# The last LayerNorm of a decoder step: PSUM released after a tile's statistics, the scaling on ScalarE, weight and bias one tile later on VectorE

### What is the reference?

```python
def layer_norm(x, g, b, eps=LN_EPS):
    xf = x.astype(F32)
    mu = jnp.mean(xf, axis=-1, keepdims=True)
    var = jnp.mean(jnp.square(xf - mu), axis=-1, keepdims=True)
    return ((xf - mu) * lax.rsqrt(var + eps) * g.astype(F32) + b.astype(F32)).astype(x.dtype)
...
    k = k * (1.0 + (a - 1.0) * k_a)
...
    def step(S, inp):
        r_t, w_t, k_t, v_t, kk_t, a_t = inp
        sa = jnp.einsum('bhvk,bhk->bhv', S, -kk_t)
        S = S * w_t[:, :, None, :] + sa[..., None] * (kk_t * a_t)[:, :, None, :] + v_t[..., None] * k_t[:, :, None, :]
        return S, jnp.einsum('bhvk,bhk->bhv', S, r_t)
...
    return out @ w_out, S_fin.astype(wkv0.dtype), x[:, -1], v_first
...
            x = layer_norm(ALPHA * x + out, ln_g[l], ln_b[l])
```

### Which lines change?

VectorE's work on a tile is split in two. `measure` forms the sums and the statistics and also the negative mean; `scaled` applies weight and bias, and is called for the tile before, behind the state operations of the present tile and ahead of its `measure`. GpSimd multiplies the negative mean by the power's result (`off`). ScalarE computes `y * rstd + off` in its new `normalise`, called for tile t-3 at the head of tile t's turn, and for the last three tiles after the loop, one of them behind the copy of the sample rows' partial sums. TensorE waits for `var_d` in place of `y_d`. In the state update, the four VectorE operations that form `k * (1 + (a - 1) * k_a)` become two.

```diff
--- before.py
+++ after.py
@@ -1310,6 +1310,8 @@
         gam, bet = sb("gam", [P, D]), sb("bet", [P, D])
         st, mv = sb("st", [P, 2, 6]), sb("mv", [P, 2])
         veps, nhalf, rstd = sb("veps", [P, 2]), sb("nhalf", [P, 1]), sb("rstd", [P, 2])
+        nmean, off = sb("nmean", [P, 2]), sb("off", [P, 2])
+        off_d, norm_d = sem("off_d"), sem("norm_d")
         ps_t = [c.enter_context(nc.psum_tensor(f"co_pst{i}", [P, AW], F32)) for i in range(4)]
         ps_m = [c.enter_context(nc.psum_tensor(f"co_psm{i}", [P, D], F32)) for i in range(2)]
         g_in = sem("g_in")
@@ -1392,7 +1394,7 @@
                     done += 1
                 pe.wait_ge(turned, at["x", t] + 2)
                 if t >= 2:
-                    pe.wait_ge(y_d, t - 1)
+                    pe.wait_ge(var_d, t - 1)
                 for hf in range(2):
                     if t == NT:
                         for kd in range(KD):
@@ -1411,10 +1413,17 @@
 
         @block.scalar
         def _(act):
+            def normalise(t):
+                m, k = rows(t), t % 2
+                act.wait_ge(off_d, t + 1)
+                nc.scalar.activation(y[0:m, k], y[0:m, k], ACT.Identity, scale=rstd[0:m, k:k + 1], bias=off[0:m, k:k + 1]).then_inc(norm_d, 1)
+
             for i, (kind, t) in enumerate(turns):
                 m = rows(t)
                 if kind == "x":
                     side.scalar(act, t)
+                    if t >= 3:
+                        normalise(t - 3)
                 for hf in range(2):
                     n = 2 * i + hf
                     act.wait_ge(tr, n + 1)
@@ -1425,8 +1434,11 @@
                         act.wait_ge(mm, t - 1)
                     nc.scalar.copy(srcT[:, t % 2, hf * 4:hf * 4 + 4, 0:m],
                                    ps_t[n % 4][:].rearrange("p (j n) -> p j n", j=4)[:, :, 0:m]).then_inc(turned, 1)
+            normalise(NT - 2)
             act.wait_ge(mm, NT + 1)
             nc.scalar.copy(part[:], ps_m[NT % 2][:]).then_inc(part_d, 1)
+            normalise(NT - 1)
+            normalise(NT)
 
         @block.gpsimd
         def _(pool):
@@ -1437,15 +1449,17 @@
                 side.gpsimd(pool, t)
                 pool.wait_ge(var_d, t + 1)
                 nc.gpsimd.tensor_tensor(rstd[0:m, k:k + 1], veps[0:m, k:k + 1], nhalf[0:m], ALU.pow).then_inc(rstd_d, 1)
+                pool.wait_ge(rstd_d, t + 1)
+                nc.gpsimd.tensor_tensor(off[0:m, k:k + 1], nmean[0:m, k:k + 1], rstd[0:m, k:k + 1], ALU.mult).then_inc(off_d, 1)
 
         @block.vector
         def _(dve):
             link = Chain(dve, link_v)
             total = [0, 0]
             nc.vector.tensor_reduce(sel[:], ident[:].rearrange("p (q r) -> p r q", q=4)[:, 0:DB], AX.X, ALU.add).then_inc(sel_d, 1)
-            for t in tiles:
+
+            def measure(t):
                 m, k = rows(t), t % 2
-                side.vector(dve, t)
                 if t == 0:
                     dve.wait_ge(g_in, 32)
                 dve.wait_ge(sum_mm, 1) if t == NT else dve.wait_ge(mm, t + 1)
@@ -1458,12 +1472,23 @@
                     link(nc.vector.scalar_tensor_tensor(y[0:m, k, cs], res[0:m, t, cs], ALPHA, ps_t[hf][0:m] if t == NT else ps_m[k][0:m, cs], ALU.mult, ALU.add))
                     link(nc.vector.bn_stats(st[0:m, hf], y[0:m, k, cs]))
                 link(nc.vector.bn_aggr(mv[0:m], st[0:m].rearrange("p a b -> p (a b)")))
+                link(nc.vector.tensor_scalar(nmean[0:m, k:k + 1], mv[0:m, 0:1], -1.0, None, ALU.mult))
                 nc.vector.tensor_scalar(veps[0:m, k:k + 1], mv[0:m, 1:2], LN_EPS, None, ALU.add).then_inc(var_d, 1)
-                dve.wait_ge(rstd_d, t + 1)
-                link(nc.vector.tensor_scalar(y[0:m, k], y[0:m, k], mv[0:m, 0:1], rstd[0:m, k:k + 1], ALU.subtract, ALU.mult))
+                dve.wait_ge(var_d, t + 1)
+
+            def scaled(t):
+                m, k = rows(t), t % 2
+                dve.wait_ge(norm_d, t + 1)
                 link(nc.vector.tensor_tensor(y[0:m, k], y[0:m, k], gam[0:m], ALU.mult))
                 nc.vector.tensor_tensor(y[0:m, k], y[0:m, k], bet[0:m], ALU.add).then_inc(y_d, 1)
                 dve.wait_ge(y_d, t + 1)
+
+            for t in tiles:
+                side.vector(dve, t)
+                if t:
+                    scaled(t - 1)
+                measure(t)
+            scaled(NT)
 
 
 JR, JW, JK, JV, JA, JG = range(6)
@@ -2773,10 +2798,8 @@
             link = self.link
             dve.wait_ge(self.c_in, 16 * self.NPAR)
             dve.wait_ge(self.vec_in, 80)
-            link(nc.vector.tensor_scalar(t[:], a_, 1.0, None, ALU.subtract))
-            link(nc.vector.tensor_tensor(t[:], t[:], ka, ALU.mult))
-            link(nc.vector.tensor_scalar(t[:], t[:], 1.0, None, ALU.add))
-            nc.vector.tensor_tensor(k2[:], k_, t[:], ALU.mult).then_inc(self.k2_d, 1)
+            link(nc.vector.scalar_tensor_tensor(t[:], a_, -1.0, ka, ALU.add, ALU.mult))
+            nc.vector.scalar_tensor_tensor(k2[:], t[:], 1.0, k_, ALU.add, ALU.mult).then_inc(self.k2_d, 1)
             dve.wait_ge(self.k2_d, 1)
             link(nc.vector.tensor_tensor(b[:], kk_, a_, ALU.mult))
             dve.wait_ge(self.s_in, 16)
```

### What did one profiled run look like?

How to read it: one execution, slowest core, us unless ns; L and a number is a source line. 1 busy time by engine, 2 the same in 40 slices (tenths; PEclk the granted TensorE clock), 3 DMA queues, 4 the chain that set the end, 5 groups by cost and what they waited for, 6 DMA issues and landing times. The chain is left out here.

```text
span 1998.1 us, 30844 instructions
## 1 busy us (share of the span) xinstructions
PE 1767.4 (88%) x11790; PEld 1040.9 (52%) x11790; DVE 1236.9 (62%) x2311; ACT 584.1 (29%) x1169; POOL 404.0 (20%) x385
## 2 busy tenths in 40 slices
PE   8999899999979998999389999998889877774967
PEld 4644554444446775564236666654344456662432
DVE  2034688888927665754596767767823345573388
ACT  0000560001125551211365455442031134341100
POOL 0101200001225551110003333310023312233030
PEclk9999999999979998988699999999999988897988
DMA  8414521231123205310762445452767387757402
GB/s 283 117 42 133 191 88 40 79 122 38 38 86 102 106 17 197 112 69 33 168 204 83 131 128 156 122 164 63 154 184 202 97 202 178 186 130 216 146 21 86
DMA packets 275519, 245.39 MB, mean 123 GB/s; under 512 B 131380, under 2 KB 228276, under 8 KB 275116
## 3 DMA queue, kind: packets, MB, share of 16 engines
q1 hardware_dynamic: 272116, 234.47, 40.2%
q0 software_dynamic: 3264, 9.02, 1.2%
HBM read 161.34 MB, written 86.63 MB: 124 GB/s over the span
## 5 line engine op out<-in xcount | busy, mean ns | idle before, releaser
L1920 PE MATMUL ri_ps<-od_w,ri_xm 128*128 128x512 f32 x512 | 228.6, 603 | 7.3 <-ACT od_big L2114 6.0
L1895 PE MATMUL ri_ps<-ri_xm,od_w 128*128 128x384 f32 (+1 forms) x768 | 231.3, 455 | 0.3 <-ACT od_big L2031 0.3
L1895 PEld LDWEIGHTS ri_ps<-ri_xm,od_w 128*128 128x128 f32 x768 | 144.2, 190 | 72.8 <-issue 0.7
L276 PE MATMUL ei_ps<-ev_w,ev_xT 128*128 128x512 f32 x384 | 167.8, 599 | 3.9 <-DMA ev_w<-in_e_w_in 3.9
L634 DVE TENSOR_SCALAR_CACHE_REDUCE ix_flags<-score,ix_cand 128x384 bf16<-128x384 f32 (+1 forms) x186 | 163.7, 943 | 12.2 <-DVE ix_cand L651 12.0
L551 PE MATMUL ix_ps<-ev_w,ev_xT 128*128 128x512 f32 x384 | 165.6, 593 | 0.0
L1920 PEld LDWEIGHTS ri_ps<-od_w,ri_xm 128*128 128x128 f32 x512 | 96.8, 192 | 123.9 <-issue 116.3
L276 PEld LDWEIGHTS ei_ps<-ev_w,ev_xT 128*128 128x128 f32 x384 | 73.5, 192 | 96.1 <-issue 96.0
L1117 PE MATMUL go_psm<-go_w,qT 128*128 128x512 f32 x256 | 118.3, 621 | 4.7 <-DVE qT L1268 4.5
L551 PEld LDWEIGHTS ix_ps<-ev_w,ev_xT 128*128 128x128 f32 x384 | 72.7, 190 | 91.0 <-issue 91.0
L551 PE MATMUL ix_ps<-ev_room,ev_xT 128*128 128x512 f32 x256 | 110.3, 592 | 0.0
(11 more groups left out here) (349 smaller groups left out, 3031.7 us busy)
## 6 DMA issues: line engine op xcount, KB each, us to landing
ev_w<-in_e_w_in SPq DMA_DIRECT2D x6, 2048.0 KB, 10.3
scratch_h<-ix_qiT SPq DMA_DIRECT2D x40, 256.0 KB
kz<-in_x_prompt SPq DMA_DIRECT2D x16, 512.0 KB, 5.7
od_w<-in_c_w_in SPq DMA_DIRECT2D x16, 512.0 KB, 6.0
od_w<-in_c_w_in SPq DMA_DIRECT2D x4, 2048.0 KB, 10.3
scratch_h<-ei_stage POOLq DMA_DIRECT2D x24, 256.0 KB, 2.3
ev_w<-scratch_h SPq DMA_DIRECT2D x3, 2048.0 KB, 18.7
go_uvg<-scratch_h SPq DMA_DIRECT2D x8, 768.0 KB, 5.3
```

The costliest lines, as they stand in the source:

```text
L276: last = nc.tensor.matmul(ps[n % NB][0:rows(t), 0:cw], xT[:, kd, t * P:t * P + rows(t)], rhs, start=(kd == 0), stop=(kd == KD - 1))
L1895: last = nc.tensor.matmul(out[:, 0:wd], w[:, ct % 2, kd, i * P:(i + 1) * P], xm[:, i, kd, lo:lo + wd], start=(kd == 0), stop=(kd == KD - 1))
L1920: last = nc.tensor.matmul(out[:], xm[:, j, kd, t * P:(t + 1) * P], w[:, a, kd], start=(kd == 0), stop=(kd == KD - 1))
```

### How fast was the old version?

| quantity | value |
| --- | --- |
| time, median of 3 runs | 2003.66 us (1999.18 to 2008.63) |
| the profiled execution's own time | 2000.86 us |
| its span | 1998.1 us |
| mean granted TensorE clock | 0.941 of full speed |
| busy: TensorE, VectorE, ScalarE, GpSimd | 88%, 62%, 29%, 20% |
| busy from 1838 to 1998 us: TensorE, VectorE, ScalarE, GpSimd | 130.70, 100.75, 14.29, 21.30 us |

### Did it help?

Change in run time: +0.52%.

| kernel | time, median (lowest to highest) | ratio to before (95% interval) |
| --- | --- | --- |
| before | 2003.66 us (1998.90 to 2008.63) | 1 |
| after | 2015.06 us (2012.70 to 2018.57) | 1.0052 (1.0030 to 1.0074) |

The change makes the kernel about half a per cent slower: 11.4 us by the medians of five runs each, 6 to 15 us by the interval. The profiled execution of after took 2015.06 us with a span of 2012.6 us.

A forecast was written before the change was run, and what follows sets the result against it. VectorE was taken to bound the output stage. State operations ending about 17 us earlier would shrink, through the exchange and serial last tiles, to 3.5 us saved at the last store; forecast 2000 us, range 1993 to 2006.

The forecast's parts named there:

- taking the scaling off VectorE ends the stretched operation: At tile 2, removing the 9.30 us subtract-and-scale (about 0.81 us elsewhere) from VectorE ends that stretch, about 8.5 us.
- the state operations end about 17 us earlier: On VectorE, the samples' state operations, followed with the profile's durations, end near 1956 us, about 17 us earlier than before.
- The order of the end: After tile 5's store, the state store starts near 1959 us and needs 7.2 us; sample rows' transposes come near 1971 us.
- VectorE would idle about 10 us: Near the end, ScalarE scales tile 6 only after the sample rows' transposes, so VectorE waits about 10 us.
- 3.5 us saved: At the stage's end, the last store comes near 1991.4 us against 1994.87, a saving below 0.2% of the time.
- The early release of the PSUM tiles: TensorE starts the next tile's products once the variance is there, about 10 us earlier, where they came 10.66 us late.
- the way to the slower side: Gated rows' store queues behind the state store and the reload is 7 us later: about 2007 us; slower had chance 0.07.

### Why was the prediction wrong, and where it held?

**Main cause of the slowdown: the samples' exchange (the store of their gated rows to DRAM and the load back) is sent too late.** Behind the state operations of tile 6, VectorE now still has to finish tile 5, and SyncE, which works in order, sends tile 5's store first, then the 2 MB state store, then the gated sample rows. The gated rows' store left 3.5 us after the last state operation had started and took 6.9 us to land behind the state store (1.4 us in the kernel before); from the last state operation to the sample rows' transposes it was 13.4 us in place of 5.8. In the code the load back waits for the state store too, which landed about 0.2 us before the gated rows did: with this order of stores the load could hardly have left earlier even if the short store had landed at once. No run separates the two. With only SyncE's order changed, so that the exchange goes ahead of tile 5's store, the stage was 7.4 us shorter and as long as in the kernel before: 143.5 us from VectorE's first operation on tile 0 to the last store in both. That kernel took 2008.2 us, 0.16% over before (interval 0.01 to 0.30%). What is left of that, some 3 us, has no counterpart in the stage of its trace, and stays open.

On SyncE's queue the Trainium skill, DMA: Bandwidth & Descriptors, section Queues, rings and completion order, says that it has one ring on each of 16 DMA engines, and that each engine consumes descriptors in ring order, though a later one may finish its write before an earlier one. The short store's 6.9 us behind the state store, against 1.4 us in the kernel before, agree with the ring order.

**The second cost: the scaling on ScalarE lengthens the end.** From the sample rows' transposes to the last store it was 5.2 us longer than in the kernel before, as each of the last tiles now goes through GpSimd's offset and ScalarE as well. With the scaling put back on VectorE this part took 17.0 us in place of 21.4. So the stage's 7.4 us are a balance: 7.6 lost in the exchange and 5.2 behind it, 5.4 won by state operations that end earlier. With the exchange sent in time the last two about cancel.

**The step that failed: that taking the scaling off VectorE ends the stretched operation.** The prediction took the 9.30 us of the subtract-and-scale beside GpSimd's large product as belonging to that operation, and let the other VectorE operations run beside GpSimd at full speed. So it had the state operations end about 17 us earlier. They ended 5.4 us earlier. The 11.6 us between are about the 4.1 and 5.7 us by which two weight multiplies were stretched (5.32 and 6.89 in place of 1.23 us) and the two waits of 1.43 us for ScalarE behind GpSimd's held-up offset, 12.6 us together. With GpSimd's two products replaced by fills that read nothing, both multiplies took 1.23 us and the stage was 9.5 us shorter, while the waits for ScalarE stayed, as GpSimd's offset was still held up by VectorE's products; in the kernel before the same replacement made it 8.9 us shorter. The collision had only changed its victim: the scaling before, the weight multiply and GpSimd's small operations after, the state product (12.96 in place of 4.42 us) when the scaling was put back on VectorE. So it explains where the expected gain went, not the loss: with both kernels without the products, the changed one is still 6.8 us longer in this stage.

The Trainium skill, SBUF — State Buffer, section Who interferes with whom, says that VectorE and GpSimd share one port pair under an exclusive lock, that a VectorE instruction with two SBUF inputs contends with a GpSimd instruction that reads SBUF but not with one that only writes it, and that `tensor_scalar` can contend through its two-port mode. The traces agree: the multiply with two SBUF inputs takes 5.32 us beside GpSimd's product, VectorE's product takes its usual 4.43 us beside the fill, and the scaling takes 3.97 us in place of 0.81 even beside the fill.

**The order of the end was right, its start was not.** That the state store would follow tile 5's store, that the sample rows would wait for it, and that VectorE would idle about 10 us for tile 6's scaling on ScalarE was foreseen; the idle time was 9.76 us. From the sample rows' transposes to the last store the prediction had 20.4 us, and it was 21.4, against 16.2 in the kernel before; from the end of the state operations to the transposes it had 15 us, and it was 13.4. With these terms nearly right, nearly the whole error in the stage comes from the state operations' end: 11.6 us less gain turns 3.5 us saved into about 8 us lost, and 7.4 were measured.

**The early release of the PSUM tiles.** TensorE's products of one tile did start about 10 us earlier, as predicted. It had no worth of its own: put into the kernel before alone, it left the stage at 143.4 us and the kernel at a ratio of 1.0005 (0.9989 to 1.0021), as TensorE then waited 9.55 us one tile later for VectorE.

**The range.** It reached to 2006 us, and the way to the slower side was put at 2007 us with a small chance. It counted a late reload, but as an addition to state operations that end early; the early end of the state operations, on which the range rested, was the uncertain term.

### What carries over to other kernels?

When an operation is stretched because another engine shares its path, moving that operation to a third engine may free nothing, as here, where another operation that shares the path took its place in time: look at what will stand beside the other engine's long operation then. Before a piece of work is moved behind another on one engine, follow the queues that issue stores in program order: a store that now waits for a later result holds up everything behind it, and a short transfer that a chain depends on must not sit behind a large one. Milestones that are counted from the start of the changed stage separate its effect from what the earlier stages vary by.

### What did the runs show of the hardware?

- A tiny operation can be held up for the length of a large one: GpSimd's operation on one column took 4.79 us in place of 0.55 when VectorE's 4.42 us product had started 0.04 us before it.
- Of two large products, the one that started later was held up, though less than 0.2 us lay between the starts: VectorE's product started 0.08 us ahead of GpSimd's in the changed kernel, and GpSimd's took 13.08 us; it started 0.18 us behind in the run with the scaling on VectorE, where VectorE's took 12.96 us and GpSimd's 8.85.
- VectorE's reduction with one input (4.42 us) and its sums with one input in PSUM (0.69 us) kept their durations beside GpSimd's products, the reduction in the changed kernel and the sums in the kernel before.
